# A mixture-of-experts router done token tile by token tile, with expert 0's tokens selected by a count

**Trace summary.** The page is one execution under the profiler, slowest core; times in us unless marked ns, Lnnn a source line. Parts: engine busy times, 40 slices in busy tenths (PEclk is TensorE's granted clock), DMA queues, the critical chain, the costliest instruction groups (busy, mean ns, idle before and its releaser), DMA issues.

```text
span 1835.0 us, 27070 instructions
## 1 busy us (share of the span) xinstructions
PE 1814.4 (99%) x9226; PEld 1536.5 (84%) x9226; DVE 1497.9 (82%) x1844; ACT 1260.3 (69%) x1643; POOL 114.0 (6%) x214
## 2 busy tenths in 40 slices
PE   9999999999999999999999999999999999999998
PEld 7888788888888899888888888888888888888886
DVE  6686777778666788675899999999999999999998
ACT  5645565556544676665777777787787777877876
POOL 2040040000000000140100000000000000000100
PEclk9999999999999999999999999999999999999999
DMA  9423568554655455515899999999999999999994
GB/s 328 157 96 138 174 179 327 202 176 146 198 191 168 157 191 190 171 46 184 302 401 356 404 374 373 393 348 413 375 366 406 350 400 376 366 406 365 383 412 181
DMA packets 239643, 512.48 MB, mean 279 GB/s; under 512 B 11036, under 2 KB 58490, under 8 KB 239498
## 3 DMA queue, kind: packets, MB, share of 16 engines
q1 hardware_dynamic: 235634, 493.08, 73.8%
q0 software_dynamic: 3808, 18.38, 2.6%
q10 hardware_dynamic: 144, 0.26, 0.0%
HBM read 505.38 MB, written 12.07 MB: 282 GB/s over the span
## 4 chain that ended last, share of the span: by engine, by line
PE 94%; DVE 3%; ACT 1%; issue 1%; DMA 0%; POOL 0%; SPq 0%; DVEq 0%; ACTq 0%; POOLq 0%
PE ps L261 25%; PE ps L263 25%; PE ps L262 25%; PE ps L2346 9%; PE ps L2349 4%; PE ps L2613 1%; DVE w_lo L254 1%; PE ps L2187 1%; PE ps L2511 1%; PE ps L2593 0%; PE ps L2110 0%; PE ps L2131 0%; PE ps L2468 0%; ACT w_hi L245 0%; DMA x_res<-in_x_dram 0%
## 5 line engine op out<-in xcount | busy, mean ns | idle before, releaser
L254 DVE TENSOR_TENSOR w_lo<-raw,w_hi 128x1024 fp32r<-128x1024 f32 x938 | 1102.8, 1224 | 143.2 <-ACT w_hi L245 142.2
L245 ACT ACTIVATE w_hi<-raw 128x1024 fp32r<-128x1024 f32 x938 | 941.8, 1055 | 257.0 <-PE ps L263 244.3
L261 PE MATMUL ps<-w_hi,a 128*128 128x512 f32 (+1 forms) x1216 | 480.5, 395 | 1.4 <-DVE arena L1803 0.7
L263 PE MATMUL ps<-w_hi,a 128*128 128x512 f32 (+1 forms) x1216 | 472.7, 389 | 0.0
L262 PE MATMUL ps<-w_lo,a 128*128 128x512 f32 (+1 forms) x1216 | 471.8, 388 | 0.0
L261 PE MATMUL ps<-w_hi,a_hi 128*128 128x512 f32 (+1 forms) x720 | 281.0, 390 | 0.9 <-DVE arena L1532 0.4
L263 PE MATMUL ps<-w_hi,a_lo 128*128 128x512 f32 (+1 forms) x720 | 279.2, 388 | 0.0
L262 PE MATMUL ps<-w_lo,a_hi 128*128 128x512 f32 (+1 forms) x720 | 279.1, 388 | 0.0
L261 PEld LDWEIGHTS ps<-w_hi,a 128*128 128x128 f32 x1216 | 228.5, 188 | 48.6 <-DVE w_lo L254 2.0
L263 PEld LDWEIGHTS ps<-w_hi,a 128*128 128x128 f32 x1216 | 228.2, 188 | 47.9
L262 PEld LDWEIGHTS ps<-w_lo,a 128*128 128x128 f32 x1216 | 228.7, 188 | 44.3
(11 more groups left out here) (380 smaller groups left out, 1422.4 us busy)
## 6 DMA issues: line engine op xcount, KB each, us to landing
raw<-in_moe_w_gate_dram SPq DMA_DIRECT2D x112, 1024.0 KB, 7.0
raw<-in_moe_w_up_dram SPq DMA_DIRECT2D x112, 1024.0 KB, 7.3
raw<-in_moe_w_down_dram SPq DMA_DIRECT2D x112, 1024.0 KB, 6.8
raw<-in_ssd_w_in_dram SPq DMA_DIRECT2D x24, 1024.0 KB, 5.0
raw<-in_w_ffn_in_dram SPq DMA_DIRECT2D x22, 1024.0 KB, 5.0
raw<-in_w_in_dram SPq DMA_DIRECT2D x21, 1024.0 KB, 6.6
raw<-in_w_ffn_out_dram SPq DMA_DIRECT2D x11, 1024.0 KB, 5.1
raw<-in_dense_w_gate_dram SPq DMA_DIRECT2D x11, 1024.0 KB, 5.2
```

The source lines that it names most:

```text
L245: nc.scalar.activation(w_hi[:, u % SPL, part], raw[:, u % RAW, part], ACT.Copy).then_inc(hi_done, 1)
L254: last = nc.vector.tensor_tensor(w_lo[:, u % SPL, part], raw[:, u % RAW, part], w_hi[:, u % SPL, part].bitcast(F32), ALU.subtract)
L261: nc.tensor.matmul(o, lh, rh, start=start, stop=False, skip_group_check=True)
L263: return nc.tensor.matmul(o, ll, rh, start=False, stop=stop, skip_group_check=True)
```

**Timings so far.**

| what | before |
|---|---|
| timed runs, median (lowest to highest) | 1834.78 us (1834.41 to 1835.32) |
| profiled execution, first to last instruction | 1835.0 us |
| PE busy | 1814.4 us, 99% |
| DVE busy | 1497.9 us, 82% |
| ACT busy | 1260.3 us, 69% |
| POOL busy | 114.0 us, 6% |
| moved by DMA | 512.48 MB |
| granted TensorE clock, mean | 0.998 |

**Reference program.**

```python
x = x + ssd_mixer(rmsnorm_2(x, ssd_norm_w), ...)
h = rmsnorm_2(x, moe_norm_w)                       # x * rsqrt(mean(x*x) + 1e-6) * w
logits = h @ w_router                              # 256 x 8
top_val, top_idx = lax.top_k(logits, 2)
gates = softmax(top_val)
combine = sum(one_hot(top_idx, 8) * gates[..., None], axis=1)
for e in range(8):                                 # w_gate, w_up: 1024 x 3584; w_down: 3584 x 1024
    out = out + combine[:, e:e+1] * ((silu(h @ w_gate[e]) * (h @ w_up[e])) @ w_down[e])
x = x + out
return rmsnorm_2(x, final_norm_w)
```

**Modification.** On PE the last unit of the SSD output (`mm_down_last`) becomes `mm_down_end`, which goes through tiles and, in each, through the two halves of the columns, and has the transposes of tile 0 ahead of the last half of tile 1. The logits go to a bank for each tile. Expert 0's tokens are found without picking: a token belongs to expert 0 if at most one of its 8 logits is greater than logit 0 (`in_zero`); a rank product for each tile (`rank_zero`) gives its slot. m_p now holds 1/rms instead of 1, and the gather takes x, not h; the gain comes in as ACT's and DVE's scale when the gathered tokens are split (`first_hi`, `first_lo`), now in eight chunks instead of two halves. The pick of the best expert comes before `first_lo`, that of the second behind it. The four rank products of all experts (`rank_all`) move behind `project(0)`, the task tables behind `w_lo` of M0+3, the positions behind the first `product`. The `stream` fillers go. The pick works on unscaled logits; the difference of the two maxima is scaled afterwards. h is made by ACT (x times 1/rms) and POOL (times the gain) instead of DVE. `split_lo` of O0+9 is split in halves around the additions to x.

```diff
+        def mm_down_end(pe, units, src_hi, src_lo, banks, middle=None):
+
+            for t in range(T):
+                for half in range(2):
+                    for i, u in enumerate(units):
+                        if t == 0 and half == 0:
+                            pe.wait_ge(lo_done, u + 1)
+                        for k in range(2):
+                            c, cols = 2 * i + k, slice(k * D + half * 512, k * D + (half + 1) * 512)
+                            mm = mm3(banks[2 * t + half][:, :], src_hi[:, c, t * P:(t + 1) * P], src_lo[:, c, t * P:(t + 1) * P],
+                                     w_hi[:, u % SPL, cols], w_lo[:, u % SPL, cols], False, c == 2 * len(units) - 1)
+                    if t == 0 and half:
+                        mm.then_inc(tile_done, 1)
+                    if t and half == 0:
+                        mm.then_inc(half_done, 1)
+                        if middle:
+                            middle()
+            mm.then_inc(unit_used, len(units))
...
+        z_more = m_rt[:, 22, :].rearrange("p (t e) -> p t e", t=T)
+        z_count, z_in, z_scale = m_rt[:, 23, 0:T], m_rt[:, 23, T:2 * T], m_rt[:, 23, 2 * T:3 * T]
+        FIRST_BANKS = (6, 7, 0, 1)
+
+        def first_tokens(c):
+            return ps[FIRST_BANKS[c // 2]][:, (c % 2) * P:(c % 2 + 1) * P]
...
-                pool.wait_ge(h_ready, T * SCALED.index("moe") + T)
+                pool.wait_ge(s_moe_g, 16)
+                for t in range(T):
+                    pool.wait_ge(h_ready, T * SCALED.index("moe") + t + 1)
+                    K.link(nc.gpsimd.tensor_tensor(h[:, t, :], h[:, t, :], moe_g, ALU.mult))
                 pool.dma_start(token_rows[0:S, :].rearrange("(t p) d -> p t d", p=P), h[:, :, :]).then_inc(rows_out, 16)
...
-                for t in range(T):
-                    act.wait_ge(x_new, UPD["ssd"] - 2 + 2 * t)
-                    C.link(nc.scalar.activation(junk, x[:, t, :], ACT.Square, accum_out=ss[:, t:t + 1]))
-                    nc.scalar.activation(sd[:, t:t + 1], ss[:, t:t + 1], ACT.Sqrt, scale=1.0 / D, bias=EPS).then_inc(sq_sum, 1)
-                    act.wait_ge(r_T, 3 * t + 1)
-                    nc.scalar.activation(m_xT[:, 4 * t:4 * t + 4, t * P:(t + 1) * P], ps[3 * t][:, :].rearrange("p (c s) -> p c s", c=4),
-                                         ACT.Copy).then_inc(r_h, 1)
-
-                act.wait_ge(r_m, 1)
-                nc.scalar.activation(m_rt[:, 20, 0:T], m_rt[:, 20, 0:T], ACT.Exp).then_inc(r_e, 1)
+                act.wait_ge(x_new, UPD["ssd"] - 2)
+                C.link(nc.scalar.activation(junk, x[:, 0, :], ACT.Square, accum_out=ss[:, 0:1]))
+                nc.scalar.activation(sd[:, 0:1], ss[:, 0:1], ACT.Sqrt, scale=1.0 / D, bias=EPS).then_inc(sq_sum, 1)
+
+                def copy_turned(t, b):
+
+                    act.wait_ge(r_T, 2 * t + b + 1)
+                    nc.scalar.activation(m_xT[:, 4 * b:4 * b + 4, t * P:(t + 1) * P],
+                                         ps[2 * t + b][:, :].rearrange("p (c s) -> p c s", c=4), ACT.Copy).then_inc(r_h, 1)
+
+                copy_turned(0, 0)
+                copy_turned(0, 1)
+                act.wait_ge(x_new, UPD["ssd"] - 1)
+                C.link(nc.scalar.activation(junk[:, low], x[:, 1, low], ACT.Square, accum_out=fin_ss[0][:, 1:2]))
+                C.link(nc.scalar.activation(fin_bias[:, 1:2], fin_ss[0][:, 1:2], ACT.Identity, scale=1.0 / D, bias=EPS))
+                copy_turned(1, 0)
+                act.wait_ge(x_new, UPD["ssd"])
+                C.link(nc.scalar.activation(junk[:, high], x[:, 1, high], ACT.Square, accum_out=fin_ss[1][:, 1:2]))
+                nc.scalar.activation(sd[:, 1:2], fin_ss[1][:, 1:2], ACT.Sqrt, scale=1.0 / D,
+                                     bias=fin_bias[:, 1:2]).then_inc(sq_sum, 1)
                 split_hi(act, M0 + 2)
 
+                def first_hi():
+
+                    for c in range(DC):
+                        if c % 2 == 0:
+                            act.wait_ge(m_gather, c // 2 + 1)
+                        last = nc.scalar.activation(a0_hi[:, c, 0:P], first_tokens(c), ACT.Copy,
+                                                    scale=vec[:, V_MOE + c:V_MOE + c + 1])
+                        if c % 2:
+                            last.then_inc(m_ahi, 1)
...
-                tokens_hi(0)
+                first_hi()
+                for t in range(T):
+                    act.wait_ge(rstd_done, 3 + t)
+                    nc.scalar.activation(h[:, t, :], x[:, t, :], ACT.Copy, scale=rstd[:, t:t + 1]).then_inc(h_ready, 1)
+                act.wait_ge(r_m, 1)
+                nc.scalar.activation(m_rt[:, 20, 0:T], m_rt[:, 20, 0:T], ACT.Exp).then_inc(r_e, 1)
+                first_silu(0, True)
                 act.wait_ge(r_tab, 1)
                 n_last = act.value_load(tasks[0:1, 14:15], min_val=1, max_val=MAX_TASKS - 1)
-                first_silu(0, True)
...
-                for u in range(5, 10):
+                for u in range(5, 9):
                     split_lo(dve, O0 + u)
                 nc.vector.tensor_tensor(wr[:, :, :], wr[:, :, :], bcast(vec[:, V_MOE:V_MOE + DC], 2, NE), ALU.mult).then_inc(r_w, 1)
                 dve.wait_ge(sq_sum, 12)
-                nc.vector.reciprocal(rstd, sd).then_inc(sy_rstd, 1)
-                dve.wait_ge(sy_rstd, 1)
-                for t in range(T):
-                    if t == 0:
+                nc.vector.reciprocal(rstd, sd).then_inc(rstd_done, 1)
+                split_lo(dve, O0 + 9, 0, (0,))
+                dve.wait_ge(rstd_done, 2)
+
+                def add_out(t, half):
+
+                    if t == 0 and half == 0:
                         dve.wait_ge(tile_done, 6)
-                    else:
+                    elif t and half == 0:
+                        dve.wait_ge(half_done, 1)
+                    elif t:
                         dve.wait_ge(unit_used, used(O0 + 7))
-                    for half in range(2):
-                        at = slice(half * 512, (half + 1) * 512)
-                        nc.vector.scalar_tensor_tensor(x[:, t, at], ps[4 + 2 * t + half][:, :], rstd[:, t:t + 1], x[:, t, at],
-                                                       ALU.mult, ALU.add).then_inc(x_new, 1)
+                    at = slice(half * 512, (half + 1) * 512)
+                    nc.vector.scalar_tensor_tensor(x[:, t, at], ps[4 + 2 * t + half][:, :], rstd[:, t:t + 1], x[:, t, at],
+                                                   ALU.mult, ALU.add).then_inc(x_new, 1)
+
+                for t, half in ((0, 0), (0, 1), (1, 0)):
+                    add_out(t, half)
+                split_lo(dve, O0 + 9, 0, (1,))
+                add_out(1, 1)
...
+                def in_zero(t):
+
+                    dve.wait_ge(r_lg, t + 1)
+                    C.link(nc.vector.tensor_scalar(z_more[:, t], ps[4 + t][:, 0:NE], ps[4 + t][:, 0:1], None, ALU.is_gt))
+                    C.link(nc.vector.tensor_reduce(z_count[:, t:t + 1], z_more[:, t], AX.X, ALU.add))
+                    nc.vector.tensor_scalar(z_in[:, t:t + 1], z_count[:, t:t + 1], 1.5, None, ALU.is_lt).then_inc(r_zero, 1)
+
+                def scale_zero(t):
+
+                    dve.wait_ge(r_zero, t + 1)
+                    dve.wait_ge(rstd_done, 3 + t)
+                    C.link(nc.vector.tensor_tensor(z_scale[:, t:t + 1], z_in[:, t:t + 1], rstd[:, t:t + 1], ALU.mult))
+
+                def pick_zero(t):
+
+                    dve.wait_ge(r_first, t + 1)
+                    nc.vector.tensor_scalar(m_p[:, t, :], slot_no, ps[6 - 3 * t][:, 0:1], z_scale[:, t:t + 1], ALU.is_equal,
+                                            ALU.mult).then_inc(m_pk, 1)
...
+                inverse(0)
+                in_zero(0)
+                dve.wait_ge(r_T, 4)
+                nc.vector.tensor_copy(m_xT[:, 4:8, P:S], ps[3][:, :].rearrange("p (c s) -> p c s", c=4)).then_inc(r_hd, 1)
+                scale_zero(0)
+                pick_zero(0)
+                inverse(1)
+                in_zero(1)
+                scale_zero(1)
+                for t in range(T):
+                    last = nc.vector.tensor_copy(lg[:, t], ps[4 + t][:, 0:NE])
+                C.link(last)
+                pick_zero(1)
+                best(lg, m1, i1, oh1)
+                C.link(nc.vector.scalar_tensor_tensor(R[3], R[2], -3e38, R[0], ALU.mult, ALU.add))
+
+                def first_lo():
+
+                    for c in range(DC):
+                        if c % 2 == 0:
+                            dve.wait_ge(m_ahi, c // 2 + 1)
+                        last = nc.vector.scalar_tensor_tensor(a0_lo[:, c, 0:P], first_tokens(c), vec[:, V_MOE + c:V_MOE + c + 1],
+                                                              a0_hi[:, c, 0:P].bitcast(F32), ALU.mult, ALU.subtract)
+                        if c % 2:
+                            last.then_inc(m_alo, 1)
+
+                first_lo()
+                best(l2, m2, i2, oh2)
```

(71 more changed lines are left out.)

115 lines of the change are left out of this document (36 added, 79 removed).

**After the run.** About level: a run takes 0.14% more time than it did.

The kernel after takes 1837.55 us (median of 21 runs, 1836.79 to 1839.22), the kernel before beside it 1835.16 (21 runs, 1834.4 to 1836.85). The ratio is 1.0014 [1.0008, 1.002]: 2.4 us more, inside the bound of about 0.2% and inside the forecast's own range. The profiled execution was timed at 1839.01 us, near the top of the 21; its span is 1.6 us less than its time.

The account below looks back on a forecast made before the run. TensorE bounds the expert loop, but VectorE's chain sets M0+6's start: 890.9 + 4.4 (GpSimd) - 0.3 = 895.0, so M0+6 starts 1.9 us later than 893.13; 1834.78 + 1.9 = 1836.7 us, range 1832.4 to 1839.2.

Parts of the forecast that it names:

- First product: TensorE's router chain up to expert 0's first product: starts at about 871.0, 4.7 us earlier.
- VectorE's chain: VectorE's work from the gathered tokens' split to M0+6's w_lo: 18.05 us plus 0.3, ready at 890.9 before GpSimd's hold.
- GpSimd: Two gain multiplications of h, 2.4 us each, hold VectorE's second pick: 4.4 us, of which 0.3 is covered.
- Rival 1: GpSimd holds VectorE for less: 0 to 3 us fall away, end between 1832.7 and 1835.3; chance 0.22.
- TensorE's waits: TensorE waits before M0+6: about 1.7 us for the selection, 1.8 for M0+2, 1.5 for M0+4, 1.3 for M0+6.
- The fall: One fall of TensorE's clock after waits at 876.5 to 881: 3 us of half clock, hidden by M0+6's wait.
- Rival 2: A second clock fall beyond 895, where TensorE is the bound, or a longer GpSimd operation: 1838.2 to 1839.8; chance 0.18.
- Rival 3: TensorE alone decides, VectorE's steps being shorter or later needed: 3.8 us less, 1831.0; chance 0.08.
- Before's margin: In the kernel before, VectorE finishes M0+6's w_lo only 0.9 us ahead of TensorE.

Follow-up runs that it names:

- e4: Changed kernel with the eight transposes of tile 0 behind the last SSD products instead of ahead of the last six; 1838.02 us beside 1835.36.
- e1: Changed kernel without GpSimd's two multiplications of h by the gain, so tasks 1 to 7 compute on other numbers; 1834.1 us beside 1835.36.
- e2: Changed kernel with 12 filler products on TensorE between the rank products and the product with M0+2; 1837.68 us beside 1835.36.
- e3: Changed kernel with VectorE's small steps of the positions done twice ahead of w_lo of M0+6; 1841.29 us beside 1835.36.
- e8: e7 with GpSimd's two gain multiplications one block later and each in two pieces of 128x512; 1832.08 us beside 1835.5.
- e9: Kernel before the change, with positions moved behind the first block's second product and the value load later, as in e7; 1836.57 us beside 1835.5.
- e7: e5 plus positions behind the first block's second product, ranks copied out of PSUM, value load behind the first task; 1834.7 us beside 1835.3.
- e5: Changed kernel with GpSimd's two gain multiplications held until behind the third product of a block and the next; 1834.16 us beside 1835.3.
- e6: Changed kernel with each GpSimd gain multiplication cut into four of 128x256, at the same place; 1836.48 us beside 1835.3.

**Why the prediction was right.**

The time, +1.9 forecast and +2.4 [+1.5, +3.7] measured, and the mechanism were right: the first product is earlier, VectorE's chain decides, GpSimd's multiplications hold it. By its own steps, in times behind Z (the forecast's less 855.45):

- **First product.** Forecast 871.0, 15.55; measured 15.98. 4.3 us earlier than before, not 4.7. The chain was right step by step, its steps a little late: the logits of tile 1 make way for the gather at 867.06 (11.54) where 866.75 (11.3) was said, and the second part of the selection matrix is written at 869.0 (13.5) where 868.6 (13.15) was said. e4 shows the part of the early transposes, 0.4.
- **VectorE's chain.** From the end of `first_lo` (872.83) it is 5.58 to M0+2, 4.55 for two units, 2.66 for tables and value load, 4.54, 0.60, 2.32 for positions and a late high part, 2.36: 22.6 us to 895.44, and M0+6 starts at 895.50. The forecast's terms gave 22.45. Two were too small: the value load's idle time is 0.96, not 0.7, and the positions with ACT's lag of 0.24 take 2.3 instead of 2.1. One was too large by 0.3: the pick with GpSimd's hold, 5.58 instead of 1.45 + 4.4. That these nearly cancel is luck.
- **GpSimd.** Two multiplications of 2.4 us each and 4.4 us held, forecast; 4.89 us for both and 2.04 + 2.17 = 4.2 measured, and e1 prices them at 3.9 by leaving them out. `w_lo` of M0+2 was put at 878.5 and began at 878.41. Rival 1, a shorter hold, falls with the two rows of 2.21 and 2.34. The first step that I let be held, the scalar_tensor_tensor, had passed at 873.02, since POOL began 0.4 us later than I had it; the next one with two SBUF inputs was held. The step of L1987 slipped between the two multiplications, so the selection was ready in time: TensorE's 1.7 us of waiting for it, forecast, did not occur, and the wait for M0+2 was 2.83 instead of 1.8.
- **TensorE's waits** for M0+4 and M0+6, 1.5 and 1.3 forecast, are 1.48 and 1.29 in e2. In the kernel after the clock's fall took their place. The fall was expected and expected to be hidden, but it was longer: about 5 us at the lower level, against 3 us priced. e2 shows that it cost nothing.
- **Rival 2** (fall beyond 895) did not occur in the trace after the change, where the wait for M0+6 was 0.57 us; in e3, with 2 us more on VectorE, it came, at 2.6 us. **Rival 3** (TensorE alone) needed both VectorE terms to be wrong; e8 takes them away by hand and reaches -3.4.
- **Before's margin.** The forecast put VectorE 0.9 us ahead of TensorE at M0+6 in the kernel before, which its trace bears out. It left out that M0+4 stood behind ScalarE there, as e9 shows.

The sum of it: M0+6 is at 39.97 instead of 39.60. Of these 0.4 us 0.16 were lost before `first_lo` ended (17.31 behind Z instead of 17.15), 0.16 are the chain's, and the rest is TensorE's start behind it. The first product's own 0.43 don't enter: M0+6 goes by VectorE.

**What to carry to other kernels.**

An earlier start of the bounding engine is worth only what the feeding engine can follow: 4.3 us were won at the first product, and 6.6 given back, because steps of VectorE had been put between it and the weights and GpSimd held two of them. Work moved to an idle engine is not free when both read SBUF: ask which small linked steps of the other engine fall beside it, and move it to where that engine has slack (3.9 us became 0.3 to 0.7). Check a moved piece against every other moved piece; e7 lost most of its gain to just that. And when a chain is shortened, ask who is next: in e9 the time only turned into waiting for ScalarE.

**What the runs showed of the hardware.**

- **A VectorE instruction on two columns can take 2.34 us.** Steps with both inputs in SBUF last until GpSimd's multiplication ends (2.21 and 2.34 in the kernel after, 2.30 in e7), however small; only the step at 875.87 slipped in between two multiplications. The reduction at 873.42, with one input, took its usual 0.17 us, but POOL had begun only 0.02 us before it. The Trainium skill, SBUF — State Buffer, section Who interferes with whom, says that tensor_reduce "never contends" on trn2 while a VectorE instruction with two SBUF inputs does; the trace agrees on the second, and on the first as far as so short an overlap can show.
- **With long instructions on both sides both are slowed.** In e5 POOL's multiplication took 3.22 us beside `w_lo` halves instead of 2.4, and the halves lost 2.2 us together. In e8 two pieces of 128x512 took 5.51 us beside `w_lo` instead of 2.4.
- **The same wait may or may not be followed by the lower clock.** M0+2's wait was 2.83 us in the kernel after and 2.80 in e4, and the clock fell behind both (0.50 in 880 to 885, and 0.66 in e4); in e3 it was 2.80 too, and the clock stayed at 1.00 to 895. It fell there behind 3.33, and in e7 behind 1.99. In e6 a wait of 2.49 was followed by no fall. The length of one wait alone does not decide it; what else does stays open.
- **A fall cost about half of its length where TensorE is the bound**: 2.6 us of the 5.3 (896.3 to 901.6) in e3, and 20.68 - 16.81 - 2.23 (the later start of the unit behind the turn) = 1.6 us of the 3.3 (907.1 to 910.4) in e7.
- **Executions reach the router at times up to 2.2 us apart** (Z from 853.3 to 855.5), while the stretch from Z to the first product is the same to 0.02 us in eight kernels. Single spans compare badly, stretches well. Whether the kernels or just the executions differ ahead of the router isn't shown, as one of each was traced; the timed runs of the kernel before lie up to 3.0 us apart (1834.66 to 1837.65, beside e8).
